# Moving a modulation matmul stage and re-tiling a depthwise convolution on VectorE

## The chip, the cores and the metric

One NeuronCore of one Trainium2 chip runs the whole program. The metric is the device time of one execution in microseconds, as the median of the runs. The work is spread over five engines that run side by side and meet at semaphores: TensorE (PE) multiplies matrices, VectorE (DVE), ScalarE (ACT) and GpSimd (POOL) work on tiles, and SyncE (SP) issues most loads.

## The reference

The reference is one step of a transformer-like layer over 1024 prompt tokens and 64 sample tokens (1088 rows, 1024 channels, float32). What matters here:

```
mod = silu(c) @ w_ada + b_ada                      # six vectors: sh1 sc1 g1 sh2 sc2 g2
h = rms_norm(x) * (1 + sc1) + sh1
a_in, b_in, q, k, v, qi, ki, wi, gl = split_cols(h @ w_in)
a = a_in[..., :1024] * sigmoid(a_in[..., 1024:])   # GLU
apad = concat([hist, a], axis=1)                   # 30 rows of history, zeros for the prompt
new_conv = apad[:, -30:]
a = depthwise causal conv of width 31 over apad, + b_dw
y_a = silu(layer_norm(a)) @ w_pa
...
x = x + g1 * (m @ w_o)
h2 = rms_norm(x) * (1 + sc2) + sh2
x = x + g2 * (square(relu(h2 @ w_1 + b_1)) @ w_2 + b_2)
```

Beside it stand a spatial gating branch (y_b) and a sparse attention branch (y_c), whose keys are picked with a threshold for each query: the 256th largest score, found by a binary search over the 31 bits of a float.

## The kernel before, in words

Activations lie transposed, with 128 channels of a tile on the partitions and the 1088 tokens (padded to 1092) along the row. Each product with a weight matrix is a run of GEMMs of 128 output channels. A float32 weight tile is split on POOL into a rounded part `whi` and a remainder `wlo` (`split_tile`, L515 and L518, 128x1024 each), and each GEMM (`gemm`, L1562 to L1571) is 72 matmuls of 364 columns in three float32r products. SP loads the raw tile (`load_w`, L426) once the split of two tiles before is done, POOL splits a tile once the GEMM of two tiles before has ended, PE starts a GEMM once its split is done. Each engine's program is written out by hand in one order; there is no scheduler, and an engine that waits holds up all that stands behind it.

The stages around the change, in PE's order, are: 8 query GEMMs; the index scores; 16 GLU GEMMs (value and gate of each of 8 channel tiles); 24 branch gate GEMMs; 8 GEMMs of u; then a join; then 8 GEMMs of v.

- **The rest of mod.** Four of the six vectors (32 tiles of 128 columns) are not needed before the join. Their weights are loaded into `wmod[0]` and `wmod[1]` and multiplied with the two columns of silu(c) by 8 matmuls of 2 columns each (`modulate`, L1585 to L1591), which write 64 columns of the PSUM tile `aux`. In the kernel before each of the 16 GLU GEMMs is followed by two such modulates.
- **The search.** DVE looks for the thresholds (L1241 to L1250) from the last score on, 31 rounds of seven counts and four small steps.
- **The convolution.** DVE then waits for all of mod, finishes it (`modulation`, L1254, and `b2g`, L1256) and runs the depthwise convolution, tile by tile (L1261 to L1288). Each tile is a row `apad[:, i]` of 30 + 1024 + 30 + 64 columns. It adds 31 taps, each as one instruction for the prompt's 1024 columns, accumulated in PSUM (`conv_p`, which is the whole of `aux`), and one for the sample's 64, accumulated in SBUF (`conv_s`, in stage 4 of `st`). The last tap writes the prompt's result straight into the row.
- **The others.** POOL forms the GLU product (L561, L563), and in the u stage it adds the conv rows and their squares into two sums (L580, two additions a tile), after ACT has squared the tile (L812). ACT's own wait for a conv tile stands in the same loop as the evacuation of the u GEMMs. POOL's split of the next u or v tile stands in a loop with the additions.
- **The join.** After the last u GEMM, PE waits for the eighth conv tile (`conv_ok`), for mod (`mod_ok` 4), transposes the conv tails (L1751), waits for POOL's sums (`c_add`) and forms the means of the layer norm (L1739). The v GEMMs follow it.

Of the kernel before, what the change touches and what calls it, by code (L numbers as in the profile page):

```python
# [15 lines left out]
ALU = mybir.AluOpType  # L16
# [111 lines left out]
def hybrid_stream_step(nc, x_prompt, x_sample, c_prompt, c_sample, cache_k, cache_v, cache_kidx, cache_conv,  # L128
# [4 lines left out]
    with ExitStack() as ctx:  # L133
# [269 lines left out]
        def _(sp):  # L403
# [42 lines left out]
            def load_wmod(i, j, half):  # L446

                if not isinstance(i, int) or i or j:
                    sp.wait_ge(ada_mm, 4 * i + (ADA1 + 2 * j + half - 1))
                sp.dma_start(wmod[half][:, :, :],  # L450
                             v_ada[:, :, bass.ds(4 * P * i + (MOD1 + 2 * j + half) * P, P)]).then_inc(wmod_ld[half], 16)

            def glu_pair(i):
# [6 lines left out]
            load_run(N_KV, win, 2 * NKV, C_K)  # L460
            load_run(N_Q, win, H, C_Q)
# [580 lines left out]
        def _(dve):  # L1042
# [210 lines left out]
            dve.wait_ge(ada_mm, ADA1 + MODS - MOD1)  # L1253
            modulation(aux[:, 0, 0:2 * (MODS - MOD1)], MOD1, MODS, 4, gain2, M_SC2, R_GN2)  # L1254
            for g in range(2):
                own.mark(nc.vector.tensor_tensor(b2g[:, g, :], mod[:, g, M_G2:M_G2 + KT], par[:, R_B2:R_B2 + KT], ALU.mult))  # L1256
            own.settle()

            conv_p, conv_s = aux[:, :, :].rearrange("p a n -> p (a n)"), st[:, 4, 0:DEC]
            pieces_in = ((conv_p, 0, SEQ), (conv_s, APW - HIST - DEC, APW - HIST))  # L1260
            with dve.Fori(0, KT) as i:  # L1261
                row = apad[:, bass.ds(i, 1), :].rearrange("p a n -> p (a n)")
                tap = wdwT[:, bass.ds(i, 1), :].rearrange("p a w -> p (a w)")

# [5 lines left out]
                for out, a, b in pieces_in:  # L1270
                    nc.vector.tensor_scalar(out, row[:, 1 + a:1 + b], tap[:, 1:2], par[:, bass.ds(i + R_BDW, 1)],
                                            ALU.mult, ALU.add).then_inc(conv_ch, 1)
# [240 lines left out]
        def _(pe):  # L1513
# [429 lines left out]
```

## Time and profile before

| | us |
|---|---|
| median of 3 runs (lowest, highest) | 2862.51 (2861.36, 2865.73) |
| the profiled execution's own time | 2862.51 |
| its span | 2860.7 |
| PE busy | 2570.1 (90%) |
| DVE busy | 1467.9 (51%) |
| POOL busy | 1166.1 (41%) |
| ACT busy | 536.4 (19%) |

The span is the time from the first to the last recorded instruction. Busy shares are means over stages that differ: the page's second part cuts the span into 40 slices of 71.5 us, and DVE is at 9 tenths of a slice through the search and the convolution (slices 7 to 16) though its mean is 51%. PE is at 9 there, and falls to 6 and 1 in the two slices from 1073 to 1216 us. What a DVE instruction costs there is therefore read from its own stage, not from the means.

### The profile page before, as it was taken

The page shows a single profiled execution, that of the slowest core. Times are in us where ns is not written, and L with a number is a line of the kernel's source. Part 1 is how long each engine was busy: PE and PEld are TensorE (multiplying, and loading weights), DVE is VectorE, ACT ScalarE, POOL GpSimd, SP SyncE. Part 2 cuts the span into 40 slices and gives each one's busy share as a digit, 9 for nine tenths or more (in the row PEclk, how much of TensorE's full clock was granted, in tenths as well). Part 3 has the DMA queues.
Part 4 walks back from the last instruction along what each step waited for, and adds up shares of the span by engine and source line. Part 5 has one row for each costly group of instructions (what it writes and reads, how often), then busy time and mean ns, then how long its engine had stood idle before and what let it go on. Part 6 is the DMA issues. An engine that isn't in the chain of part 4 may idle for free.

```text
span 2860.7 us, 37734 instructions
## 1 busy us (share of the span) xinstructions
PE 2570.1 (90%) x14370; PEld 2415.7 (84%) x14370; DVE 1467.9 (51%) x2141; ACT 536.4 (19%) x680; POOL 1166.1 (41%) x593
## 2 busy tenths in 40 slices
PE   7798879999999991685879999999599999999998
PEld 7698859999999991584535599999599999999998
DVE  1512279998999999797566512221532221122112
ACT  2213561111000020411254400000210001000101
POOL 3432302333333371391022256555555445544552
PEclk6799988999999996795599999999799999999999
DMA  7122203333222220211300056642001111111112
GB/s 259 33 55 63 90 10 89 88 88 88 91 91 91 91 91 30 74 44 56 102 23 15 20 184 205 199 150 86 23 26 49 52 37 40 48 51 37 40 44 81
DMA packets 258050, 217.08 MB, mean 76 GB/s; under 512 B 10529, under 2 KB 236931, under 8 KB 257725
## 3 DMA queue, kind: packets, MB, share of 16 engines
q1 hardware_dynamic: 222164, 127.29, 15.2%
q10 hardware_dynamic: 35817, 88.84, 9.0%
q8 instruction: 47, 0.77, 0.1%
q14 instruction: 22, 0.18, 0.0%
HBM read 163.90 MB, written 52.20 MB: 76 GB/s over the span
## 4 chain that ended last, share of the span: by engine, by line
PE 64%; DVE 16%; issue 14%; ACT 2%; DMA 2%; DVEq 1%; POOL 1%; SPq 0%; ACTq 0%; POOLq 0%
PE acc L1568 52%; DVE st L1276 2%; PE aux L1589 2%; PE acc L1843 2%; PE acc L1536 1%; DVE mx L1430 1%; DVE score L1196 1%; DVE st L1105 1%; PE acc L1794 1%; PE acc L1580 1%; PE acc L1818 1%; DVE aux L1276 1%; PE acc L1789 1%; DVE st L1426 1%; DVE probs L1426 1%
## 5 line engine op out<-in xcount | busy, mean ns | idle before, releaser
L1568 PE MATMUL acc<-xa,whi 128*128 128x364 f32 x4176 | 1061.8, 336 | 11.6 <-DVE st L1296 5.0
L1568 PEld LDWEIGHTS acc<-xa,whi 128*128 128x128 f32 x4176 | 762.7, 194 | 13.9 <-issue 12.2
L515 POOL TENSOR_TENSOR whi<-raw,one 128x1024 fp32r<-128x1024 f32 (+2 forms) x201 | 334.3, 1663 | 904.9 <-PE acc L1568 713.4
L1568 PE MATMUL acc<-xa,wlo 128*128 128x364 f32 x2088 | 700.5, 335 | 0.0
L1568 PE MATMUL acc<-xb,whi 128*128 128x364 f32 x2160 | 536.1, 329 | 2.9 <-POOL wlo L518 2.9
L518 POOL TENSOR_TENSOR wlo<-raw,whi 128x1024 fp32r<-128x1024 f32 (+2 forms) x201 | 433.0, 2154 | 15.8
L1568 PEld LDWEIGHTS acc<-xa,wlo 128*128 128x128 f32 x2088 | 404.2, 194 | 0.0
L1568 PE MATMUL acc<-xf,whi 128*128 128x364 f32 x1536 | 382.1, 330 | 6.3 <-issue 6.3
L1568 PEld LDWEIGHTS acc<-xb,whi 128*128 128x128 f32 x2160 | 384.2, 189 | 3.2 <-POOL wlo L518 3.2
L1568 PE MATMUL acc<-xb,wlo 128*128 128x364 f32 x1080 | 355.3, 329 | 0.0
L1276 DVE SCALAR_TENSOR_TENSOR aux<-apad,wdwT,aux 128x1024 f32<-128x1024 f32 x232 | 298.1, 1285 | 0.7 <-DVE st L1276 0.4
L1568 PEld LDWEIGHTS acc<-xf,whi 128*128 128x128 f32 x1536 | 273.0, 189 | 6.6 <-issue 6.6
L1568 PE MATMUL acc<-xf,wlo 128*128 128x364 f32 x768 | 252.5, 329 | 0.0
L1499 DVE SCALAR_TENSOR_TENSOR x1T<-acc,mod,x1T 128x728 f32<-128x728 f32 (+2 forms) x192 | 102.7, 590 | 274.7 <-PE acc L1568 274.7
L1487 DVE TENSOR_TENSOR st<-st 128x1092 f32<-128x1092 f32 x32 | 61.1, 1910 | 319.8 <-ACT st L1013 319.8
L1568 PEld LDWEIGHTS acc<-xb,wlo 128*128 128x128 f32 x1080 | 203.8, 189 | 0.0
L1231 DVE TENSOR_SCALAR_CACHE_REDUCE st<-score,s_cand 128x1024 f32<-128x1024 f32 (+6 forms) x217 | 176.2, 861 | 2.2
L1454 DVE TENSOR_TENSOR st<-acc,st 128x1092 f32<-128x1092 f32 x24 | 31.1, 1296 | 233.5 <-PE acc L1568 213.4
L1568 PEld LDWEIGHTS acc<-xf,wlo 128*128 128x128 f32 x768 | 145.1, 189 | 0.0
L1276 DVE SCALAR_TENSOR_TENSOR st<-apad,wdwT,st 128x64 f32<-128x64 f32 x232 | 133.1, 574 | 0.0
L1843 PE MATMUL acc<-ptb,vtok 128*128 128x512 f32 (+2 forms) x152 | 85.4, 646 | 26.7 <-DVE xa L1412 25.9
L1017 ACT ACTIVATE xf<-st 128x1092 fp32r<-128x1092 f32 x32 | 35.8, 1120 | 381.1 <-PE acc L1568 327.3
(254 smaller groups left out, 2625.5 us busy)
## 6 DMA issues: line engine op xcount, KB each, us to landing
raw<-in_w_in_dram SPq DMA_DIRECT2D x72, 512.0 KB, 3.7
wmod<-in_w_ada_dram SPq DMA_DIRECT2D x32, 512.0 KB, 4.5
raw<-in_w_dram SPq DMA_DIRECT2D x32, 512.0 KB, 4.1
raw<-in_w_dram SPq DMA_DIRECT2D x64, 256.0 KB, 2.7
gate_d<-st ACTq DMA_DIRECT2D x24, 546.0 KB, 2.8
st<-gate_d ACTq DMA_DIRECT2D x24, 546.0 KB, 4.8
m_d<-st ACTq DMA_DIRECT2D x16, 546.0 KB, 3.6
st<-m_d ACTq DMA_DIRECT2D x16, 546.0 KB, 5.7
```

The costliest lines, as they stand in the source:

```text
L515: nc.gpsimd.tensor_tensor(whi[:, s, 0:k, 0:m], part, one[:, 0:1].unsqueeze(2).broadcast_to([P, k, m]), ALU.mult).then_inc(w_hi, 1)
L518: nc.gpsimd.tensor_tensor(wlo[:, s, 0:k, 0:m], part, whi[:, s, 0:k, 0:m].bitcast(F32), ALU.subtract).then_inc(w_split, 1)
L1017: nc.scalar.activation(xf[:, 0, j, :], stage(2 + j % 2), ACT.Copy).then_inc(f_hi, 1)
L1231: nc.vector.tensor_scalar(st[0:rows(t), 4, first:first + WIDTH[t]], score_of(t), bar_of(u, t), float(short), ALU.is_ge, ALU.add, accum_out ...
L1276: nc.vector.scalar_tensor_tensor(out, row[:, w + a:w + b], tap[:, w:w + 1], out, ALU.mult, ALU.add).then_inc(conv_ch, 1)
L1426: nc.vector.scalar_tensor_tensor(part, bias_of(t), -float(2.0 ** (-8.0 * (i % H + 1) / H)), wide(i % 2, t), ALU.mult, ALU.add).then_inc(lg ...
L1454: ins = nc.vector.tensor_tensor(chunks(stage(j)), product((n + j) % 2), chunks(stage(j)), ALU.mult)
L1487: nc.vector.tensor_tensor(stage(2 + j % 2), stage(j % 2), stage(j % 2), ALU.mult).then_inc(f_ok, 1)
L1499: ins = nc.vector.scalar_tensor_tensor(row, part, mod[:, grp, M_G2 + j:M_G2 + j + 1], row, ALU.mult, ALU.add)
L1568: last = nc.tensor.matmul(acc[0:m, s, c, 0:CW], w[:, s, k, 0:m], x[:, half, k, CW * c:CW * (c + 1)], start=(k == 0 and p == 0), stop=(k == ...
L1589: last = nc.tensor.matmul(aux[:, 0, bass.ds(8 * i + (4 * j + 2 * half), 2)], wmod[half][:, k, :], cT[:, :, k], start=(k == 0), stop=(k == ...
L1843: nc.tensor.matmul(acc[:, 0, 2, 0:G * rows(t)], vtok[0:kr, kt, DH * n:DH * (n + 1)], ptb[0:kr, i % 3, 0:G * rows(t)], start=(b == 0), stop ...
```

## The change

Two things are moved and one is rewritten.

1. The 32 modulates no longer follow the GLU GEMMs in pairs. One follows each of the 24 gate and 8 u GEMMs; SP issues the loads of two weight tiles and then of two `wmod` tiles for each pair.
2. DVE runs the convolution right after the search, and finishes mod after the convolution.
3. The convolution of a tile runs over the whole row of 1118 output columns, in two halves of 559, with both accumulated in SBUF (stage 4 of `st`). It covers the 30 columns between prompt and sample as well, which nothing reads. The last tap no longer writes the row; a copy of 1024 columns does.

```diff
             load_run(N_KV, win, 2 * NKV, C_K)
             load_run(N_Q, win, H, C_Q)
+            with sp.Fori(0, KT) as i:
                 for j, col in enumerate((C_VAL, C_GATE)):
                     load_w(N_GLU + 2 * i + j, win[:, :, bass.ds(P * i + col, P)], (N_GLU + j) % 2)
-                    for half in range(2):
-                        load_wmod(i, j, half)
             sp.wait_ge(out_dma, 32)
-            glu_pair(0)
-            with sp.Fori(1, KT) as i:
-                glu_pair(i)
-            load_run(N_GATE, win, 3 * KT, C_GL)
-            load_run(N_U, win, KT, C_U)
+            gate_pair(0)
+            with sp.Fori(1, 3 * KT // 2) as i:
+                gate_pair(i)
...
@@ VectorE @@
-            dve.wait_ge(ada_mm, ADA1 + MODS - MOD1)
-            modulation(aux[:, 0, 0:2 * (MODS - MOD1)], MOD1, MODS, 4, gain2, M_SC2, R_GN2)
...
-            conv_p, conv_s = aux[:, :, :].rearrange("p a n -> p (a n)"), st[:, 4, 0:DEC]
-            pieces_in = ((conv_p, 0, SEQ), (conv_s, APW - HIST - DEC, APW - HIST))
             with dve.Fori(0, KT) as i:
...
+                conv = st[:, 4, 0:CONV_N]
+                halves = ((0, CONV_N // 2), (CONV_N // 2, CONV_N))
...
-                for m, w in enumerate(range(2, CONV_W)):
-                    for c, (out, a, b) in enumerate(pieces_in):
+                for m, w in enumerate(list(range(2, CONV_W)) + [0]):
+                    for c, (a, b) in enumerate(halves):
                         dve.wait_ge(conv_ch, 2 * CONV_W * i + (2 * m + c + 1))
-                        nc.vector.scalar_tensor_tensor(out, row[:, w + a:w + b], tap[:, w:w + 1], out,
+                        nc.vector.scalar_tensor_tensor(conv[:, a:b], row[:, w + a:w + b], tap[:, w:w + 1], conv[:, a:b],
                                                        ALU.mult, ALU.add).then_inc(conv_ch, 1)
...
+                nc.vector.tensor_scalar(row[:, 0:SEQ], conv[:, 0:SEQ], 1.0, None, ALU.mult)
...
+            dve.wait_ge(ada_mm, ADA1 + MODS - MOD1)
+            modulation(aux[:, 0, 0:2 * (MODS - MOD1)], MOD1, MODS, 4, gain2, M_SC2, R_GN2)
...
@@ TensorE @@
+            gemm_pairs(N_GLU, 2 * KT, xa, ev_act, N_GLU)
             pe.wait_ge(hist_ok, 1)
-            with pe.Fori(0, KT) as i:
-                for j in range(2):
-                    pe.wait_ge(ev_act, 2 * i + (N_GLU + j - 1))
-                    gemm(2 * i + (N_GLU + j), (N_GLU + j) % 2, xa)
-                    for half in range(2):
-                        modulate(i, j, half)
-            gemm_pairs(N_GATE, 4 * KT, xa, ev_act, N_GATE)
+            with pe.Fori(0, (N_VG - N_GATE) // 2) as i:
+                for j in range(2):
+                    pe.wait_ge(ev_act, 2 * i + (N_GATE + j - 1))
+                    gemm(2 * i + (N_GATE + j), (N_GATE + j) % 2, xa)
+                    modulate(i, j)
```

How the instructions stand on DVE at the end of the search (`s_cand` is its last result), before:

```order
L1250 TENSOR_TENSOR s_cand<-s_acc,s_flip 128x7
L1076 TENSOR_TENSOR mod<-aux,mod_b 128x32 x2
L1079 SCALAR_TENSOR_TENSOR gain_90<-mod,par 128x8 x2
L1256 TENSOR_TENSOR b2g<-mod,par 128x8 x2
...
L1271 TENSOR_SCALAR aux<-apad,wdwT,par 128x1024
L1271 TENSOR_SCALAR st<-apad,wdwT,par 128x64
```

and in the changed kernel, with its own line numbers:

```order
L1254 TENSOR_TENSOR s_cand<-s_acc,s_flip 128x7
...
L1269 TENSOR_SCALAR st<-apad,wdwT,par 128x559
L1269 TENSOR_SCALAR st<-apad,wdwT,par 128x559
...
L1274 SCALAR_TENSOR_TENSOR st<-apad,wdwT,st 128x559
```

The four small groups on `mod`, `gain` and `b2g` now stand behind the eighth conv tile, and the accumulator of every tap is `st` in SBUF, where it was `aux` in PSUM for 1024 of the columns.

On SP, at the seam between GLU tiles and the rest, the changed kernel has two raw tiles and then the two `wmod` tiles:

```order
L428 DMA raw<-in_w_in_dram 128x8x128 x2
L450 DMA wmod_83<-in_w_ada_dram 128x8x128
L450 DMA wmod_84<-in_w_ada_dram 128x8x128
```

where the kernel before had both `wmod` tiles behind each single raw tile of the GLU stage:

```order
L428 DMA raw<-in_w_in_dram 128x8x128
L450 DMA wmod_83<-in_w_ada_dram 128x8x128
L450 DMA wmod_84<-in_w_ada_dram 128x8x128
L428 DMA raw<-in_w_in_dram 128x8x128
```

So the load of a pair's first raw tile now stands behind a load of `wmod` that waits for the modulate of the tile just before it.

## Rows read from the trace of the kernel before

**Rows 1.** The waits of all engines: who waited for whom, total, times, longest.
```profile
PE aux L1751 <- DVE apad L1287: 71.7, 1, 71.7
```
**Rows 2.** Timeline at the join: start, duration, engine, line, tiles, idle before and releaser.
```profile
1156.16 3.69 PE L1751 MATMUL aux<-ident,ctail 128*30 128x128 f32 x16 [71.67 <-DVE apad L1287]
...
1162.59 6.51 PE L1739 MATMUL acc<-st,mean_d 128*128 128x364 f32 x12 [2.74 <-POOL st L580]
```
**Rows 3.** Timeline of DVE from the last search result to the first conv tile.
```profile
694.62 0.17 DVE L1250 TENSOR_TENSOR s_cand<-s_acc,s_flip 128x7 int32<-128x7 int32 x1 [0.21 <-DVE s_bit L1248]
699.96 0.29 DVE L1076 TENSOR_TENSOR mod<-aux,mod_b 128x32 f32<-128x32 f32 x2 [5.17 <-PE aux L1589]
...
703.83 0.35 DVE L1268 TENSOR_SCALAR ctail<-apad  x2 [0.52 <-POOL apad L563]
```
**Rows 4.** The chain of waits in the GLU stage: start, duration, piece.
```profile
439.94 3.47 PE aux L1589 x32
443.41 13.62 PE acc L1568 x72
```
**Rows 5.** Stretches: length, busy of PE, PEld, DVE, ACT, POOL, granted clock, DMA, GB/s.
```profile
445.00:447.00 2.00, 2.00 (x8) 2.00 (x8) 1.96 (x3) 0.00 (x0) 0.00 (x0) 0.50 0.92 270
704.00:758.00 54.00, 54.00 (x327) 54.00 (x326) 52.62 (x66) 4.34 (x4) 17.20 (x8) 1.00 0.25 81
```
**Rows 6.** Timeline of DVE, the starts of the first two rounds of the search.
```profile
430.64 0.23 DVE L1241 SCALAR_TENSOR_TENSOR s_cand<-s_acc,s_bit,s_flip 128x7 int32<-128x7 int32 x1 [0.21 <-DVE s_flip L1238]
...
437.69 0.23 DVE L1241 SCALAR_TENSOR_TENSOR s_cand<-s_acc,s_bit,s_flip 128x7 int32<-128x7 int32 x1 [0.39 <-DVE s_bit L1248]
```
**Rows 7.** POOL's groups by form, 425 to 695 us: busy, mean ns, idle before.
```profile
L518 POOL TENSOR_TENSOR wlo<-raw,whi 128x1024 fp32r<-128x1024 f32 x15 | 35.9, 2395 | 1.2
```
**Rows 8.** Timeline of DVE and POOL in the first conv tile.
```profile
713.28 0.28 DVE L1276 SCALAR_TENSOR_TENSOR st<-apad,wdwT,st 128x64 f32<-128x64 f32 x1
713.55 1.29 DVE L1276 SCALAR_TENSOR_TENSOR aux<-apad,wdwT,aux 128x1024 f32<-128x1024 f32 x1
713.62 1.90 POOL L515 TENSOR_TENSOR whi<-raw,one 128x1024 fp32r<-128x1024 f32 x1 [10.12 <-PE acc L1568]
714.75 0.84 DVE L1276 SCALAR_TENSOR_TENSOR st<-apad,wdwT,st 128x64 f32<-128x64 f32 x1
...
715.59 2.41 POOL L518 TENSOR_TENSOR wlo<-raw,whi 128x1024 fp32r<-128x1024 f32 x1
716.71 1.37 DVE L1276 SCALAR_TENSOR_TENSOR st<-apad,wdwT,st 128x64 f32<-128x64 f32 x1
```
**Rows 9.** DVE's groups by form, the whole span.
```profile
L1196 DVE SCALAR_TENSOR_TENSOR score<-st,wi,score 128x640 f32<-128x640 f32 x7 | 6.2, 884 | 0.9 <-ACT st L772 0.3
L1479 DVE TENSOR_SCALAR x1T<-x1T,b2g 128x1024 f32<-128x1024 f32 x8 | 5.9, 740 | 0.0
L1196 DVE SCALAR_TENSOR_TENSOR score<-st,wi,score 128x512 f32<-128x512 f32 x7 | 5.3, 752 | 0.7
```
**Rows 10.** Timeline of DVE from the first to the second conv tile.
```profile
757.06 0.19 DVE L1287 COPY apad<-st 128x64 f32 x1
758.14 0.35 DVE L1268 TENSOR_SCALAR ctail<-apad  x2 [0.89 <-DVE apad L1287]
```
**Rows 11.** Timeline of DVE and POOL just behind the join (layer norm of the conv rows).
```profile
1186.69 1.29 DVE L1322 TENSOR_TENSOR apad<-apad,st 128x1092 f32 x1
...
1188.21 2.84 POOL L515 TENSOR_TENSOR whi<-raw,one 128x1024 fp32r<-128x1024 f32 x1 [4.92 <-PE acc L1568]
1189.22 2.99 DVE L1322 TENSOR_TENSOR apad<-apad,st 128x1092 f32 x1
1191.14 3.33 POOL L518 TENSOR_TENSOR wlo<-raw,whi 128x1024 fp32r<-128x1024 f32 x1
...
1195.54 1.28 DVE L1322 TENSOR_TENSOR apad<-apad,st 128x1092 f32 x1
```
**Rows 12.** POOL's groups by form, 704 to 1086 us.
```profile
L580 POOL TENSOR_TENSOR st<-st,apad 128x1092 f32<-128x1092 f32 x6 | 15.3, 2545 | 0.5 <-issue 0.5
```

More of the change, by code:

```diff
@@ L444, in load_run, with load_wmod, gate_pair @@
                         load_w(n0 + 2 * i + j, view[:, :, bass.ds(2 * P * i + (col + P * j), P)], (n0 + j) % 2)
[L446 to L453, printed above, removed]
+            def load_wmod(i, j):
+                if not isinstance(i, int) or i:
+                    sp.wait_ge(ada_mm, 2 * i + (ADA1 + j - 1))
+                sp.dma_start(wmod[j][:, :, :], v_ada[:, :, bass.ds(2 * P * i + (MOD1 + j) * P, P)]).then_inc(wmod_ld[j], 16)
+            def gate_pair(i):
+                for j in range(2):
+                    load_w(N_GATE + 2 * i + j, win[:, :, bass.ds(2 * P * i + (C_GL + P * j), P)], (N_GATE + j) % 2)
+                for j in range(2):
+                    load_wmod(i, j)
+            load_run(N_KV, win, 2 * NKV, C_K)
+            load_run(N_Q, win, H, C_Q)
+            with sp.Fori(0, KT) as i:
                 for j, col in enumerate((C_VAL, C_GATE)):
                     load_w(N_GLU + 2 * i + j, win[:, :, bass.ds(P * i + col, P)], (N_GLU + j) % 2)
[L457 to L461 removed]
             sp.wait_ge(out_dma, 32)
[L463 to L467 removed]
+            gate_pair(0)
+            with sp.Fori(1, 3 * KT // 2) as i:
+                gate_pair(i)
+            with sp.Fori(0, KT // 2) as i:
+                for j in range(2):
+                    load_w(N_U + 2 * i + j, win[:, :, bass.ds(2 * P * i + (C_U + P * j), P)], (N_U + j) % 2)
+                for j in range(2):
+                    load_wmod(i + 3 * KT // 2, j)
             load_run(N_VG, win, KT, C_V)
@@ L1269, in _ @@
                                             row[:, a:a + HIST], 1.0, None, ALU.mult)
-                for out, a, b in pieces_in:
-                    nc.vector.tensor_scalar(out, row[:, 1 + a:1 + b], tap[:, 1:2], par[:, bass.ds(i + R_BDW, 1)],
+                for a, b in halves:
+                    nc.vector.tensor_scalar(conv[:, a:b], row[:, 1 + a:1 + b], tap[:, 1:2], par[:, bass.ds(i + R_BDW, 1)],
                                             ALU.mult, ALU.add).then_inc(conv_ch, 1)
-                for m, w in enumerate(range(2, CONV_W)):
-                    for c, (out, a, b) in enumerate(pieces_in):
+                for m, w in enumerate(list(range(2, CONV_W)) + [0]):
+                    for c, (a, b) in enumerate(halves):
@@ L1288, in _ @@
+                nc.vector.tensor_scalar(row[:, TOK:NT], conv[:, 0:NT - TOK], 0.0, None, ALU.mult)
+                nc.vector.tensor_copy(row[:, SEQ:TOK], conv[:, CONV_N - DEC:CONV_N]).then_inc(conv_ok, 1)
                 dve.wait_ge(conv_ok, i + 1)
+            dve.wait_ge(ada_mm, ADA1 + MODS - MOD1)
+            modulation(aux[:, 0, 0:2 * (MODS - MOD1)], MOD1, MODS, 4, gain2, M_SC2, R_GN2)
+            for g in range(2):
+                own.mark(nc.vector.tensor_tensor(b2g[:, g, :], mod[:, g, M_G2:M_G2 + KT], par[:, R_B2:R_B2 + KT], ALU.mult))
@@ L1583, in gemm_as_ready, with modulate @@
                 last.then_inc(prod, 1)
-            def modulate(i, j, half):
-                pe.wait_ge(wmod_ld[half], 32 * i + 16 * (j + 1))
+            def modulate(i, j):
+                pe.wait_ge(wmod_ld[j], 16 * i + 16)
                 for k in range(KT):
-                    last = nc.tensor.matmul(aux[:, 0, bass.ds(8 * i + (4 * j + 2 * half), 2)], wmod[half][:, k, :], cT[:, :, k],
+                    last = nc.tensor.matmul(aux[:, 0, bass.ds(4 * i + 2 * j, 2)], wmod[j][:, k, :], cT[:, :, k],
                                             start=(k == 0), stop=(k == KT - 1))
```

11 lines of the change are left out of this document (removed).

## The prediction

> **What bounds the kernel now.** I read the waits first, since PE is busy for 90% of the span and only its gaps can be won. The longest wait of PE on one other instruction is 71.7 us, once, for the eighth conv tile [rows 1]. The timeline at the join shows where: PE begins the transposes of the conv tails at 1156.16 after 71.67 us idle [rows 2], so its last u GEMM ended at 1084.5 and the convolution on DVE sets when the join opens. Behind the conv's end the way to the layer norm's means runs over ACT's square and POOL's two additions: PE's transposes end at 1156.16 + 3.69 = 1159.85, and the means start at 1162.59, released by POOL [rows 2]. So two numbers decide the change: when the convolution ends on DVE, against 1156.1 now, and whether PE is then still earlier. Everything behind the join is the same code on the same tiles, so I carry the shift of the join to the end one for one.
>
> DVE's way to that point is search, mod, convolution, without a pause but one of 5.17 us for the last modulate [rows 3]. The search starts its first round at 430.64 [rows 6] and ends at 694.8, the first conv tile starts at 703.83 [rows 3], and the convolution takes 1156.1 - 703.8 = 452.3 us.
>
> **Part 1, the modulates.** Two modulates take 3.47 us, a GLU GEMM 13.62 [rows 4]; in the gate stage 54 us hold 327 matmuls, so a GEMM of 72 takes 11.9 us [rows 5]. The difference of 1.7 us is the clock: behind the modulates of 2 columns the granted clock is 0.50, which is 1.2 GHz, and in the gate stage it is 1.00, 2.4 GHz [rows 5]. The first GLU GEMM ends at 439.94 [rows 4], so the 16 now end at 439.9 + 15 x 11.9 = 618.4. The 32 gate and u GEMMs then cost 11.9 + 1.74 each, if one modulate is too short to bring the clock down, and 1.7 more if it isn't: PE ends the u stage at 618.4 + 32 x 13.64 = 1055, or at 1109. Either is before the join as computed below, so this term is worth nothing by itself; PE only waits longer. SP's loads don't become late: the raw tile that stands behind the `wmod` load is issued at the start of a GEMM and its split may start only at that GEMM's end, 11.9 us later, and the two tiles of 524 KB take 3.9 us at the 270 GB/s of [rows 5].
>
> What it does change is POOL's rhythm. POOL's splits follow the GEMMs, and GLU GEMMs at 11.9 instead of 17.1 us bring more splits into the search.
>
> **Part 2, the search.** A clean round takes 437.69 - 430.64 = 7.05 us [rows 6], 31 of them 218.6 us. The search took 694.8 - 430.6 = 264.2, so 45.6 us are lost. What is lost lies on the steps of 7 columns: they have one input or two in SBUF, and they stand still while POOL runs a tile. In that time POOL ran 15 splits of two instructions [rows 7] and 7 GLU products: 37, so 1.23 us each. In the changed kernel it has 16 splits and 8 products by 618, and another split for each 13.6 us, 7 by 715: 54 instructions, 66 us. The search ends at 430.6 + 218.6 + 66 = 715. The wait for mod is gone and its small instructions are moved, so the first conv tile starts there at about 715.5: 11.7 us later than now, though three waits were taken away. The lower bound is a search as long as before, with the conv at 695; I take 715.5, since the count of POOL's instructions is the only thing in the row that explains the 45.6.
>
> **Part 3, the convolution, without POOL.** Now a pair of taps is 1024 columns into PSUM and 64 into SBUF: 713.28 to 714.75, 1.47 us [rows 8]. Thirty pairs are 44.1; with the first pair, the two copies, the tail rows and the gap of 0.89 between tiles [rows 10] a clean tile is about 47.6, eight are 381. So 452.3 - 381 = 71 us are lost to POOL.
>
> Changed, an instruction has 559 columns with three SBUF operands. The score sums on DVE are the same form in a stretch where POOL is idle: 752 ns for 512 columns and 884 for 640 [rows 9], so 800 for 559. Instructions overlap a little: one of 1.29 us at 713.55 is followed at 714.75 [rows 8], 0.09 earlier than its end. With 0.08 that is 0.72 a piece, 1.44 a pair, 43.2 for thirty. The first pair is a one-input form, which does 1024 columns in 740 ns [rows 9], so about 0.43 each, 0.86. The new copy of 1024 columns is of that form too: 0.66. With the gap, the tail rows and the two small copies, 1.9 together [rows 10], a tile is 46.6 and eight are 373. That is 8 less than the 381 of now: the 30 columns that nobody reads are paid by the 64-column instruction that is gone. The bounds: without the overlap each of 480 instructions takes 0.80, and the sum is 38 higher; below 0.72 I see no row.
>
> **Part 4, POOL against DVE.** This is the term that decides. The first row in question is what a split costs a conv tile now: the 64-column instruction takes 0.28 alone, 0.84 under `whi` and 1.37 under `wlo`, while the 1024-column one with its accumulator in PSUM takes 1.29 either way [rows 8]. A split costs DVE 0.56 + 1.09 = 1.65 us, of POOL's 1.90 + 2.41, because the long instruction runs on beside it. Thirty-two splits make 53 and the additions of the first seven tiles (14 of them) the other 18.
>
> The second row is what it costs when both inputs and the output are in SBUF, as all will be. Behind the join two such instructions of 1092 columns take 1189.22 - 1186.69 = 2.53 without POOL, and the next two, under one split, 1195.54 - 1189.22 = 6.32 [rows 11]: 3.79 us lost, nearly all of POOL's time. They take turns: DVE's 2.99 us instruction ends about 1.2 us after POOL's first, and POOL's 3.33 holds its own wait for DVE. An addition of 2.54 [rows 12] should cost 2.54 x 3.79 / 4.31 = 2.24; I take 2.35.
>
> How many fall into the convolution: POOL has 32 splits between the GLU loop and the second v tile, which its loops place ahead of the eighth conv tile as now. By 715.5 PE has done (715.5 - 618.4) / 13.64 = 7 GEMMs and POOL 7 of these, so 25 are left, at 3.79 = 95 us, and 14 additions at 2.35 = 33. The loss is 128 us where it was 71.
>
> The Trainium skill says the same thing as a rule (SBUF — State Buffer, section "SBUF: two separate sides"): VectorE with two SBUF inputs and GpSimd reading SBUF exclude each other on a shared pair of ports, the first one holding it for its whole instruction. By that rule the loss would be POOL's whole 4.31 us a split and 2.54 an addition, 25 x 4.31 + 14 x 2.54 = 143 us; the rows make it a little less, and I stay with them.
>
> **Part 5, mod behind the convolution.** By the timeline its instructions take 0.3 us each without POOL [rows 3], so some 1 us stands between the last conv tile and `mod_ok`, and PE's transposes end at about +4.7 us. POOL's additions end at +6.5 [rows 2] and still come last, so this costs nothing. If the additions got in its way it would be 1 to 2 us.
>
> **The sum.** The convolution ends at 715.5 + 373 + 128 = 1216.5, against 1156.1: 60.4 us later, of which 11.7 is the later start, -8 the clean convolution, and 57 POOL. The profiled execution took 2862.5 us (span 2860.7), which is the median of the runs, so the forecast is 2862.5 + 60.4 = 2923 us, slower by 2.1%.
>
> **Rivals.**
>
> - *DVE and POOL meet no more than now.* If a 559-column instruction lost to a split only what the 64-column one loses today, the loss would be 25 x 1.65 + 14 x 1.3 = 59 us, the join at 1147.5, the time 2854, faster by 0.3%. For it: the same opcode in the same loop, and the only difference is where the accumulator lies. It decides from the point where a split costs DVE under 2 us. Against it: the pair of rows behind the join shows 3.79 for two instructions of this kind [rows 11].
> - *The search isn't slowed.* The conv then starts at 695, with one or two splits more in it: 2862.5 + 60.4 - 20.5 + 6 = 2908. The loss per POOL instruction depends on how the small steps fall against the splits, which is chance.
> - *No overlap between the halves.* Two instructions of equal length in turn on one tile, each waiting for a semaphore of the one before last: 38 us more, 2961. For it: the 64-column instructions show no overlap (713.28 + 0.28 = 713.56) [rows 8]. Against it: the long ones do.
> - *PE becomes the bound.* Its u stage would have to end after 1216; at half clock after every modulate it ends at 1109. It can't, unless loads are late by 3 us a GEMM; then the time would be at 2930 and over.
> - *Two SBUF inputs run at half the rate.* The instruction would take 1.38 us, 480 of them 278 us more, and the time would be 3200. The score sums have exactly two such inputs and do 512 columns in 752 ns [rows 9], which leaves almost nothing of it. This is a point of the Trainium skill (Vector Engine (DVE) Microarchitecture Reference, section "Points that are easy to get wrong"), which the trace doesn't bear out here.
>
> **How the numbers follow.** The forecast with its own spread of 2900 to 2945 (28 splits or 22, 3.5 to 4.3 us each) has 0.62, the unslowed search 0.12, no overlap 0.12, DVE and POOL meeting no more than now 0.08, PE or loads 0.03, half rate 0.01, and 0.02 is left for what I don't see. A run of this kernel can be told from no change at about 0.2%, 5.7 us. Faster has the first rival, 0.08; same 0.03, for mixtures of it with a late search; slower 0.89. The range is 2890 to 2962: it takes in the unslowed search below and the missing overlap above, and leaves out the first rival.
>
> **What would show it.** The 559-column instruction at 0.80 us where POOL is idle, and at 2 to 3 us when it meets a split, twice a split; conv tiles of 58 to 63 us; the search ending at 705 to 720; PE's last u GEMM at 1055 to 1110 and a wait of PE for the conv of 105 to 160 us instead of 71.7; the granted clock of the GLU stage at 1.00. I am wrong if conv tiles take under 55 us (then the ports don't collide as behind the join), or if PE's idle time before the tail transposes is shorter than now.

## The result, and the profile after

| | before | after |
|---|---|---|
| median of 4 runs each, us | 2861.94 | 2968.45 |
| lowest to highest, us | 2861.14 to 2865.73 | 2963.05 to 2970.22 |
| span of the profiled execution, us | 2860.7 | 2964.3 |
| PE waits for the conv's end, us | 71.7 [rows 1] | none |
| PE waits for POOL's splits of gate and u weights | none | 185.6, 8 times |
| first conv tile to the last | 703.8 to 1156.1 | 677.6 to 1092.7 |
| PE starts the layer norm's means | 1162.59 [rows 2] | 1267.32 |

The ratio is 1.0366 (95% interval 1.0353 to 1.038): 106.5 us slower, where 60.4 were forecast. The time is 6.5 us above the range. The sign was right, but not the reason. The join is late by 1267.32 - 1162.59 = 104.7 us, so nearly the whole loss lies ahead of it, yet the convolution, which was to be late by 60 us, ends 63 us **earlier** than before. Line numbers of the changed kernel differ by a few: L1274 is the tap, L519 and L522 are the split's `whi` and `wlo`, L1566 the GEMM, L1587 the modulate, L584 POOL's additions, L1749 the transposes of the tails, L1737 the means.

The page after, its busy times, its chain by engine and one of its groups (busy, mean ns, idle before):

```profile
span 2964.3 us, 37748 instructions
PE 2556.6 (86%) x14370; PEld 2403.5 (81%) x14370; DVE 1416.6 (48%) x2149; ACT 536.7 (18%) x680; POOL 1438.2 (49%) x593
...
PE 67%; DVE 12%; POOL 11%; issue 5%; DMA 2%; ACT 2%; SPq 0%; DVEq 0%; ACTq 0%; POOLq 0%
...
L519 POOL TENSOR_TENSOR whi<-raw,one 128x1024 fp32r<-128x1024 f32 (+2 forms) x201 | 604.3, 3006 | 806.7 <-PE acc L1566 801.9
```

DVE is less busy than before (1467.9 us), PE has the same matmuls, and POOL has the same 593 instructions but 272 us more of them. Nearly all of it is in one line: the 201 `whi` took 334.3 us and now take 604.3. A share of 11% for POOL in the chain, where it was 1%, says that this is on the path. The waits (total, times, longest) name who is waited for:

```profile
PE acc L1566 <- POOL wlo L522: 189.1, 9, 26.2
...
DVE mod L1080 <- PE aux L1587: 167.0, 1, 167.0
```

Eight of the nine waits, 185.6 us, stand ahead of gate and u GEMMs; the ninth, 3.4 us at 2053, has its like in the kernel before (2.9 us). The second line is the reverse of [rows 1]: now DVE has done its tiles and waits for PE's last modulate. The groups of POOL from 677 to 1095 us show what became of the splits:

```profile
L519 POOL TENSOR_TENSOR whi<-raw,one 128x1024 fp32r<-128x1024 f32 x16 | 301.3, 18834 | 78.9 <-PE acc L1566 78.9
L522 POOL TENSOR_TENSOR wlo<-raw,whi 128x1024 fp32r<-128x1024 f32 x16 | 40.3, 2519 | 1.3
```

A `whi` lasts 18.8 us in the mean, where it takes 1.9 us. The timeline of the first conv tile shows that the mean hides two kinds:

```profile
684.77 38.78 POOL L519 TENSOR_TENSOR whi<-raw,one 128x1024 fp32r<-128x1024 f32 x1 [9.37 <-PE acc L1566]
718.87 2.92 DVE L1274 SCALAR_TENSOR_TENSOR st<-apad,wdwT,st 128x559 f32<-128x559 f32 x4
721.83 2.27 DVE L1277 TENSOR_SCALAR apad<-st 128x1024 f32 x1
723.63 2.67 POOL L522 TENSOR_TENSOR wlo<-raw,whi 128x1024 fp32r<-128x1024 f32 x1
...
726.26 1.91 POOL L519 TENSOR_TENSOR whi<-raw,one 128x1024 fp32r<-128x1024 f32 x1
726.35 0.97 PE L1566 MATMUL acc<-xa,whi 128*128 128x364 f32 x2 [26.23 <-POOL wlo L522]
```

POOL starts `whi` at 684.77, eight taps into the tile's 60, and ends it at 723.55, under the first instruction of another kind. The taps don't feel it: all 60 run 0.714 us apart. It is not a turn that POOL takes and DVE gives back; POOL gets none until the run of taps is over. The next split then goes through at once, in the copies between two tiles, and the one after falls into the next run of taps. DVE pays only there: the copy of 1024 columns takes 2.27 us, the one of 4 columns behind it 2.3, and the next tile's first pair 3.2. So PE gets weights for two GEMMs in a tile of 52 us instead of one in 13.75. In the chain of waits the eight tiles stand like a comb (start, duration, piece; three teeth and the end):

```profile
684.77 38.78 POOL whi L519
730.34 10.61 issue
740.98 34.88 POOL whi L519
...
792.76 35.42 POOL whi L519
...
1054.96 34.84 POOL whi L519
1092.60 14.07 PE acc L1566 x72
1108.34 12.07 PE acc L1566 x72
```

Of the 32 gate and u GEMMs 16 fall into the 415 us of convolution, and 12 are still to do behind it: 1092.6 to 1257.95. PE's stages as forecast would have ended at 1055, the last modulate included. With 185.6 us of waits, 15 us because the GEMM behind each wait takes 13.5 to 14.6 us and the others 12.2 (granted clock 0.81 in the 14 us from 726, behind a wait of 26 us), and 3.5 us because GEMM and modulate take 13.75 us for 13.64, they end at 1259.6.

### The profile page after: what moved, and what is told of

It reads as the page before. It is cut to its first block, busy times and chain, and to the rows that moved or that the text cites. A ratio compares the mean times of both kernels' runs of the same rounds, so it can differ in the third digit from the quotient of the medians.

```text
span 2964.3 us, 37748 instructions
## 1 busy us (share of the span) xinstructions
PE 2556.6 (86%) x14370; PEld 2403.5 (81%) x14370; DVE 1416.6 (48%) x2149; ACT 536.7 (18%) x680; POOL 1438.2 (49%) x593
## 4 chain that ended last, share of the span: by engine, by line
PE 67%; DVE 12%; POOL 11%; issue 5%; DMA 2%; ACT 2%; SPq 0%; DVEq 0%; ACTq 0%; POOLq 0%
PE acc L1566 57%; POOL whi L519 10%; PE acc L1841 2%; DVE mx L1428 1%; PE acc L1534 1%; DVE score L1200 1%; DVE st L1109 1%; DMA raw<-in_w_in_dram 1%; PE acc L1792 1%; PE acc L1578 1%; PE aux L1587 1%; PE acc L1816 1%; POOL wlo L522 1%; PE acc L1787 1%; DVE probs L1424 1%
## 5 line engine op out<-in xcount | busy, mean ns | idle before, releaser
L1566 PE MATMUL acc<-xa,whi 128*128 128x364 f32 x4176 | 1054.9, 334 | 196.9 <-POOL wlo L522 185.6
L519 POOL TENSOR_TENSOR whi<-raw,one 128x1024 fp32r<-128x1024 f32 (+2 forms) x201 | 604.3, 3006 | 806.7 <-PE acc L1566 801.9
L1566 PEld LDWEIGHTS acc<-xa,whi 128*128 128x128 f32 x4176 | 754.2, 192 | 199.9 <-POOL wlo L522 186.3
L1566 PE MATMUL acc<-xa,wlo 128*128 128x364 f32 x2088 | 694.5, 333 | 0.0
L1566 PE MATMUL acc<-xb,whi 128*128 128x364 f32 x2160 | 535.9, 329 | 3.4 <-POOL wlo L522 3.4
L522 POOL TENSOR_TENSOR wlo<-raw,whi 128x1024 fp32r<-128x1024 f32 (+2 forms) x201 | 435.0, 2164 | 15.7
L1566 PEld LDWEIGHTS acc<-xa,wlo 128*128 128x128 f32 x2088 | 400.1, 192 | 0.0
L1566 PE MATMUL acc<-xf,whi 128*128 128x364 f32 x1536 | 382.1, 330 | 6.3 <-issue 6.3
L1566 PEld LDWEIGHTS acc<-xb,whi 128*128 128x128 f32 x2160 | 384.0, 189 | 3.8 <-POOL wlo L522 3.8
L1566 PE MATMUL acc<-xb,wlo 128*128 128x364 f32 x1080 | 355.3, 329 | 0.0
L1274 DVE SCALAR_TENSOR_TENSOR st<-apad,wdwT,st 128x559 f32<-128x559 f32 x480 | 342.3, 789 | 0.0
L1566 PEld LDWEIGHTS acc<-xf,whi 128*128 128x128 f32 x1536 | 273.0, 189 | 6.6 <-issue 6.6
L1566 PE MATMUL acc<-xf,wlo 128*128 128x364 f32 x768 | 252.5, 329 | 0.0
L1566 PEld LDWEIGHTS acc<-xb,wlo 128*128 128x128 f32 x1080 | 203.7, 189 | 0.0
L1566 PEld LDWEIGHTS acc<-xf,wlo 128*128 128x128 f32 x768 | 145.1, 189 | 0.0
L617 POOL TENSOR_SCALAR st<-st,ri 128x128 f32<-128x128 f32 (+8 forms) x18 | 29.1, 1618 | 192.1 <-DVE ri L1402 192.1
L795 ACT ACTIVATE st<-acc 128x1092 f32<-128x1092 f32 x24 | 26.0, 1082 | 504.3 <-PE acc L1566 504.3
```

The costliest lines, as they stand in the source:

```text
L519: nc.gpsimd.tensor_tensor(whi[:, s, 0:k, 0:m], part, one[:, 0:1].unsqueeze(2).broadcast_to([P, k, m]), ALU.mult).then_inc(w_hi, 1)
L522: nc.gpsimd.tensor_tensor(wlo[:, s, 0:k, 0:m], part, whi[:, s, 0:k, 0:m].bitcast(F32), ALU.subtract).then_inc(w_split, 1)
L1274: nc.vector.scalar_tensor_tensor(conv[:, a:b], row[:, w + a:w + b], tap[:, w:w + 1], conv[:, a:b], ALU.mult, ALU.add).then_inc(conv_ch, 1)
L1566: last = nc.tensor.matmul(acc[0:m, s, c, 0:CW], w[:, s, k, 0:m], x[:, half, k, CW * c:CW * (c + 1)], start=(k == 0 and p == 0), stop=(k == ...
```

## The experiments

The start of the convolution lies anywhere from 669.7 to 680.5 us in the twelve profiles of the changed kernel and of its edits that have the same search (e2_conv_alone and e7_same_alu are edits of the kernel before), so differences of a few us between single kernels say little; the lengths of `whi` do.

Theory **G**: what keeps POOL out is that DVE's instructions follow each other without a gap; a gap lets it in. The rivals come one by one below. All kernels are edits of the changed one unless said. Ratios with an interval are of 4 runs; the others are one run beside a kernel-before median of 2863.7 to 2864.3.

### e1_gap: a wait for the instruction just before

```
-    dve.wait_ge(conv_ch, 2 * CONV_W * i + (2 * m + c + 1))
+    dve.wait_ge(conv_ch, 2 * CONV_W * i + (2 * m + c + 2))
```

> The changed kernel, but each tap instruction of the convolution also waits for the one just before it (the other half), so that VectorE has a short gap after every instruction. In the changed kernel POOL's whi stood still for 35 to 39 us in each conv tile, until the tile's last tap. Theory G (POOL gets the shared SBUF ports only where VectorE's next instruction isn't already there when one ends): POOL gets in after one VectorE instruction, whi is at most 3 us long, PE's u stage isn't starved, and the convolution, 422 us clean (0.82 us an instruction) and about 136 us of POOL, ends near 1235: time about 2941 us. Theory P (VectorE's instructions with two SBUF inputs have priority over POOL, gap or not): whi stays at 38 to 42 us in each tile, the conv ends near 1146 and 12 GEMMs are left behind it: about 3018 us.

Measured: 3002.63 us. The timeline where a split meets the taps (DVE's rows, then POOL's):

```profile
727.98 0.80 DVE L1274 SCALAR_TENSOR_TENSOR st<-apad,wdwT,st 128x559 f32<-128x559 f32 x1 [0.15 <-DVE st L1274]
728.96 2.17 DVE L1274 SCALAR_TENSOR_TENSOR st<-apad,wdwT,st 128x559 f32<-128x559 f32 x1 [0.18 <-DVE st L1274]
...
728.48 2.04 POOL L519 TENSOR_TENSOR whi<-raw,one 128x1024 fp32r<-128x1024 f32 x1 [9.01 <-PE acc L1566]
```

The mechanism is G's: POOL waits for one instruction at most, and DVE loses a turn. The 28 `whi` of the convolution take 2.16 us in the mean, and the waits in the middle of each tile are gone. PE waits 179.5 us for DVE at the join, and 53.0 once, at 1099, for a split that stands behind POOL's addition of a late conv tile. The time is 62 us off, since I had reckoned a gap at 0.03 us, as it is behind the join, and it is 0.15 to 0.18: taps stand 0.97 us apart and the convolution itself became the bound.

### e2_conv_alone: only the new convolution

The kernel before, with its modulates in the GLU stage and mod ahead of the convolution, and only the tap loop of the change.

> The kernel before with the new convolution alone (two halves of 559 columns in SBUF); the modulates stay behind the GLU GEMMs. If the loss of the change is POOL standing still during conv tiles: two splits a tile instead of four or five, 15 GEMMs left when the conv ends at about 1122, u stage over at about 1300, time about 3000 us, slower than the changed kernel. If instead the moved modulates with their loads are what starves PE, this one keeps POOL's rhythm: about 2938 us by the turns of the prediction, or less.

Measured: 3022.37 us. The stalls are there, eight `whi` of 34.45 to 36.16 us, and PE waits for `wlo`:

```profile
PE acc L1562 <- POOL wlo L518: 211.1, 9, 27.1
```

So the stalls need no moved modulates, and the new convolution alone costs 158 us.

### e3_move_alone: only the modulates

The modulates follow the gate and u GEMMs, mod comes behind the convolution, and the taps are those of before, in PSUM. For this the 64 columns of the modulates go to free columns of the GEMM's own PSUM tile, ahead of each GEMM, as the convolution has `aux`.

> The other part alone: modulates with the gate and u GEMMs and mod finished behind the convolution, but the convolution as in the kernel before (1024 columns in PSUM, 64 in SBUF). Its 32 modulates stand just ahead of their GEMMs and write spare columns 448 to 479 of the third bank of each GEMM's own accumulator, since aux is taken. If the convolution's accumulator is the whole loss, the search ends at about 677 as in the changed kernel, the conv takes 381 us clean and 28 splits x 1.65 + 18 us of POOL, ends at about 1122, PE's u stage at about 1060, and the join is 34 us earlier than in the kernel before: about 2829 us, faster by 1.2%. If the moved modulates cost something themselves (late loads, the clock), it is 2860 or more.

Measured: 2832.38 us (2827.96 to 2835.31), ratio 0.9891 (0.9874 to 0.9907), 32 us faster. The group of POOL's `whi` from 677 to 1130 us, and then the transposes:

```profile
L519 POOL TENSOR_TENSOR whi<-raw,one 128x1024 fp32r<-128x1024 f32 x28 | 53.0, 1892 | 220.6 <-PE acc L1584 220.6
...
1122.76 3.36 PE L1767 MATMUL aux<-ident,ctail 128*30 128x128 f32 x16 [64.79 <-DVE mod L1294]
```

No `whi` is held up beside taps whose accumulator lies in PSUM. The transposes answer to the first of [rows 2], 33.4 us earlier. The change holds one half that gains 32 us and one that costs more than four times as much. The conv starts at 672.2 instead of 703.8, and that is the gain.

### e4_one_wide: one tap instruction of 1118 columns

```
-    halves = ((0, CONV_N // 2), (CONV_N // 2, CONV_N))
+    halves = ((0, CONV_N),)
```

> The changed kernel with one instruction of 1118 columns for each tap instead of two of 559, all in SBUF; each depends on the one before, so there is a gap after each. Theory G: 1.41 us an instruction, POOL takes turns with them, whi under 4 us, conv from 677 to about 677 + 364 + 136 = 1177, time about 2884 to 2890 us. Theory P (priority whatever the gap): whi stands still for 35 us a tile as in the changed kernel, about 2960 us.

Measured: 2902.28 us. With a single chain each instruction needs the one before, so the gap is there, and it is 0.18 us again; the mean `whi` of the convolution is 2.30 us. Its 240 gaps are 43 us, and PE waits 136.4 us for DVE. The time is 12 us over the range expected, which had a gap of 0.03 us in its 1.41 us an instruction.

### e7_same_alu: another operation behind the join

In the kernel before, `ALU.mult` of L1324, the second of the two instructions of [rows 11], becomes `ALU.subtract`. Its result differs; only its time counts. Rival **O**: behind the join POOL got in because two instructions with different operations alternate.

> The kernel before, but in the layer norm of the conv rows behind the join the multiplication by the root is a subtraction too (the output of that branch is not the reference's), so that sixteen TENSOR_TENSOR subtractions stand in a row. Theory O: POOL's first whi there stands still until the run is over, 6 to 12 us instead of 2.84. Theory G or a theory of the waits: 2.8 us as before. Time of the whole 2863 to 2875 us.

Measured: 2862.95 us, and the row that answers to the `whi` of [rows 11] (2.84 us):

```profile
1188.70 2.86 POOL L515 TENSOR_TENSOR whi<-raw,one 128x1024 fp32r<-128x1024 f32 x1 [4.89 <-PE acc L1568]
```

So it wasn't the change of operation that let POOL in there. Whether it would open a run of sixty, no run shows: here POOL asks only five instructions into the run, and it will turn out below that so early it gets in anyway.

### e6_immediate: a constant as the tap's factor

```
-    nc.vector.scalar_tensor_tensor(..., tap[:, w:w + 1], conv[:, a:b],
+    nc.vector.scalar_tensor_tensor(..., 0.125, conv[:, a:b],
```

It leaves out the tap weights. Rival **S**: the third SBUF operand holds POOL off.

> The changed kernel with the constant 0.125 as factor of every tap in place of the weight, which is read from SBUF as a column (the conv is not the reference's). The instructions behind the join have no such column either, and let POOL in. Theory G: no change, whi stands still for 33 to 38 us a tile; instructions are about 0.06 us shorter, tiles about 48 us, time about 2970 us, since fewer splits fall into the gaps in the same time or as many. Theory S (the fetch of the next instruction's column of weights keeps the ports): whi under 3 us, time near 2900 us.

Measured: 2939.19 us, 31 us under what I expected, with stalls of 30.9 to 35.1 us; PE waits 159.1 us for `wlo`. S falls. The instruction is shorter, 729 ns for 789, so the runs and the stalls are.

### e5_two_opcodes and e10_all_tt: the kind of instruction

In e5_two_opcodes the second half's taps are plain `tensor_tensor` additions and the first half's stay as they are; in e10_all_tt all 60 are additions. Both leave the weights out of those taps. The rival here is O in its other sense, the instruction's kind.

> The changed kernel, but the second half's taps are plain additions (TENSOR_TENSOR of row and conv, the tap's weight left out, so the conv is not the reference's); the first half's stay SCALAR_TENSOR_TENSOR. No gap is added. Theory G (only a gap between two VectorE instructions lets POOL in): POOL's whi still stands still for 33 to 38 us a tile, time about 2960 us. Theory O (a run of the same instruction is what keeps the ports; behind the join, where a multiplication and a subtraction took turns, POOL got in without a gap): whi under 3 us, conv tiles of 57 to 62 us, time about 2900 to 2930 us.

> The changed kernel with all 60 taps of a tile as plain additions (TENSOR_TENSOR, weights left out, the conv not the reference's), each overlapping the one before as in the changed kernel. When every second instruction was one, POOL got in. Theory Q (it is the opcode: a run of SCALAR_TENSOR_TENSOR keeps the ports, TENSOR_TENSOR gives them up at its end): whi under 3 us, conv tiles about 56 us, time about 2870 us. Theory R (only a change of opcode or a gap lets POOL in): whi stands still for 33 us a tile, time about 2950 us.

Measured: 2874.94 and 2929.18 us, 25 us under the range of O and 21 under R's figure; the stalls tell the theories apart. First e5_two_opcodes where a split comes (DVE's rows, then POOL's), then the first `whi` that meets e10_all_tt's taps:

```profile
697.46 0.72 DVE L1275 TENSOR_TENSOR st<-apad,st 128x559 f32<-128x559 f32 x1
698.11 2.43 DVE L1278 SCALAR_TENSOR_TENSOR st<-apad,wdwT,st 128x559 f32<-128x559 f32 x1
700.46 2.94 DVE L1275 TENSOR_TENSOR st<-apad,st 128x559 f32<-128x559 f32 x1
703.32 0.79 DVE L1278 SCALAR_TENSOR_TENSOR st<-apad,wdwT,st 128x559 f32<-128x559 f32 x1
...
697.99 1.95 POOL L519 TENSOR_TENSOR whi<-raw,one 128x1024 fp32r<-128x1024 f32 x1 [8.59 <-PE acc L1570]
```

```profile
683.88 31.84 POOL L519 TENSOR_TENSOR whi<-raw,one 128x1024 fp32r<-128x1024 f32 x1 [9.29 <-PE acc L1566]
```

This refutes G as I had it: in e5_two_opcodes there is no gap (each instruction starts before the last has ended), and POOL gets in at once. A run of either kind alone keeps it out. So a change of kind does what a gap does. e5_two_opcodes is also the kernel that the prediction described, with pairs of taps 1.36 us apart for 1.44: DVE and POOL take turns.

### e11_rare_gap, e12_gap_mid, e13_gap_first: how long a run it takes

A gap ahead of every 8th instruction; ahead of the 21st and 41st tap alone; ahead of the first tap alone. The edit is the same, the last of them being

```
+    dve.wait_ge(conv_ch, 2 * CONV_W * i + (2 * m + c + 1 + (m == 0 and c == 0)))
```

Theory **N**: POOL gets in while the run without gap is still short, and no longer from some count on. Rival **F**: what counts is how the run began, whether its first instruction had to wait.

> The changed kernel with a gap on every eighth instruction of the convolution only (every fourth pair's first waits for the instruction just before it). Theory G: POOL gets in at each gap, so whi and wlo each take up to 5.7 us longer than alone and never more, PE is hardly starved, conv tiles about 61 us, time about 2905 us. If one gap isn't enough (several in a row are needed), whi still stands still for most of a tile and the time is about 2965 us.

> The changed kernel with a gap at two places of a tile only: before the 21st and the 41st tap instruction. With a gap on every eighth, POOL got in everywhere, also between two instructions without a gap, so a gap is not the door itself. Theory N (POOL is kept out once a run without a gap is longer than some 8 instructions): requests early in a run get in within 0.7 us, later ones wait until the next gap, 14 us at most; time 2900 to 2935 us. Theory F (what matters is how the run begins: the first tap instruction overlapping the one-input instruction before it): the first run of a tile keeps POOL out until the gap, the second and third don't.

> The changed kernel with one gap in a tile, ahead of the first tap instruction. Theory F: POOL gets in everywhere, whi under 3 us, time about 2900 us. Theory N: as the changed kernel, whi stands still for about 35 us a tile, time about 2968 us.

Measured: 2901.13, 2890.31 and 2969.12 us. e12_gap_mid (DVE, then POOL), and then e13_gap_first:

```profile
681.88 14.33 DVE L1274 SCALAR_TENSOR_TENSOR st<-apad,wdwT,st 128x559 f32<-128x559 f32 x20
696.39 20.20 DVE L1274 SCALAR_TENSOR_TENSOR st<-apad,wdwT,st 128x559 f32<-128x559 f32 x18 [0.18 <-DVE st L1274]
...
687.64 10.31 POOL L519 TENSOR_TENSOR whi<-raw,one 128x1024 fp32r<-128x1024 f32 x1 [9.37 <-PE acc L1566]
698.04 2.77 POOL L522 TENSOR_TENSOR wlo<-raw,whi 128x1024 fp32r<-128x1024 f32 x1
701.40 2.48 POOL L519 TENSOR_TENSOR whi<-raw,one 128x1024 fp32r<-128x1024 f32 x1 [0.59 <-PE acc L1566]
```

```profile
682.10 42.80 DVE L1274 SCALAR_TENSOR_TENSOR st<-apad,wdwT,st 128x559 f32<-128x559 f32 x60 [0.20 <-DVE st L1269]
...
687.58 39.07 POOL L519 TENSOR_TENSOR whi<-raw,one 128x1024 fp32r<-128x1024 f32 x1 [9.37 <-PE acc L1566]
```

e11_rare_gap came as expected. e12_gap_mid is 10 us under its range, e13_gap_first 1 us from N's figure.

In e12_gap_mid POOL asks at 687.64, 8 instructions into the run (5.76 us / 0.714), and waits for the gap at 696.39: 8.4 us over its 1.9. At 701.40, right behind its own last turn, it waits 0.6. I placed all 27 `whi` recorded from 677 to 1095 by how long DVE had then run without a gap or a turn of POOL's. Of the 15 asked for up to 6.2 instructions in, 14 waited 0.6 us at most and one 10.9. Of the 12 asked for 7.4 to 12.6 in, ten waited 1.8 to 8.4 us, each until DVE's next gap or the tile's last tap. The other two waited not at all, but they met no run: one came at 908.21, inside the gap from 908.14 to 908.32, the other at 866.95, behind a tile's last tap. So the count has one exception, at 4.5 instructions, that I can't explain.

In e11_rare_gap, where no run is longer than 8, all 27 waited under 1 us (the group from 677 to 1095 us):

```profile
L519 POOL TENSOR_TENSOR whi<-raw,one 128x1024 fp32r<-128x1024 f32 x27 | 59.2, 2192 | 193.4 <-PE acc L1566 193.4
```

POOL gets in between gapless instructions too, which G had not allowed and from which N was formed. In e13_gap_first a gap at the run's beginning alone changes nothing, the stall is 39.07 us. F falls, N stands. What it is in the chip that counts is not shown. Whether it is instructions or time isn't either, since I changed no width with the count. One row speaks for instructions: behind the join, POOL gets its turn though it asks at 1188.21, 6.6 us but only five instructions after the run's start:

```profile
1181.61 1.30 DVE L1322 TENSOR_TENSOR apad<-apad,st 128x1092 f32 x1 [0.32 <-DVE st L1088]
```

In the changed kernel 5.8 us and eight instructions were already too late. But behind the join every second instruction starts 0.03 us after the end of the one before, and that may count as a gap.

### e8_phases and e9_unrolled: a version that beats both

With the accumulators back in PSUM POOL doesn't meet them. e8_phases is e3_move_alone with the prompt's 1024 columns as two halves of 512 in two PSUM banks, all their taps first, and the sample's 31 small taps behind them in two chains in SBUF. e9_unrolled is the same with the eight tiles written out:

```
-    with dve.Fori(0, KT) as i:
+    for i in range(KT):
```

> The part with the modulates (as in the run that moves them alone), with a convolution that keeps POOL's ports free longer: for each tile first all 62 instructions of the prompt, in two halves of 512 columns accumulated in the two PSUM banks, then the sample's 31 of 64 columns in SBUF in two interleaved chains. The prompt's 1.33 us a tap meets no split at all, the sample's 8.7 us at most one or two: tiles of about 53 us instead of 56.4, the join about 25 us earlier, time about 2808 us against 2832. Rival: halves of 512 in PSUM cost more than 0.67 us each in turn (a dispatch or PSUM cost for short instructions, 0.75 us), and it is 2832 to 2850 us.

> The run with the convolution in two phases, with its eight tiles written out one after the other instead of a loop. There each turn of the loop cost 3.9 us on VectorE for which nothing was waited for (0.9 us in the shorter loop before), and tiles took 53.7 us. If that time is the loop's own (fetching its code again), it goes: tiles of about 50 us, the join about 28 us earlier, time about 2801 us. If not, 2828 us as before.

Measured: e8_phases 2828.43 us (ratio 0.9874, 0.9858 to 0.9891), e9_unrolled **2796.3 us** (2795.26 to 2801.59; ratio 0.9766, 0.9749 to 0.9784). e8_phases misses 2808 by 20 us; its timeline and then e9_unrolled's at the same place, the start of the second tile, say most of why:

```profile
733.65 0.35 DVE L1266 TENSOR_SCALAR ctail<-apad  x2 [3.92 <-issue]
```

```profile
722.87 0.22 DVE L1293 TENSOR_TENSOR apad<-st 128x64 f32<-128x64 f32 x1
723.12 0.27 DVE L1266 TENSOR_SCALAR ctail<-apad 128x30 f32<-128x30 f32 x2
...
1090.26 3.67 PE L1775 MATMUL aux<-ident,ctail 128*30 128x128 f32 x16 [32.50 <-DVE mod L1302]
```

The tap instructions ran as expected (512 columns 0.66 us apart), but between two tiles the loop had 3.3 to 3.9 us of idle time, 23.9 us in seven turns, where it had 0.8 to 0.9 a turn [rows 10]. Written out, the gap is gone, and the convolution ends 30.3 us earlier. The gaps are 23.9 of it. The convolution also starts 7.4 us earlier, as the search ends earlier, which nothing in the edit explains, and 1 us is lost again. That the engine loads its code again at each turn is likely but not shown: the page of e8_phases has 59 packets on the instruction queue q14, that of e9_unrolled 27, that of the changed kernel 22. PE now waits 32.5 us at the join, for 71.7 before.

## Why the prediction was right or wrong

**What bounds, and the carrying over, right.** The join decided, and its shift of 104.7 us came out as 106.5 at the end. But of the two numbers that the prediction named for it, the second decided: whether PE is still earlier than the convolution. It was not.

**Part 1, right.** The first `gate` work follows at 617.7 (forecast 618.4). One modulate doesn't bring the clock down: the stretch of a gate GEMM and its modulate (length, busy of PE, PEld, DVE, ACT, POOL, granted clock, DMA, GB/s) has 1.00, that is 2.4 GHz, and splits follow 13.75 us apart.

```profile
645.00:657.00 12.00, 12.00 (x73) 12.00 (x74) 10.92 (x33) 0.00 (x0) 2.82 (x2) 1.00 0.66 178
...
677.00:1092.00 415.00, 229.97 (x1383) 229.29 (x1381) 408.42 (x536) 17.31 (x16) 336.55 (x30) 0.76 0.22 62
```

"PE ends the u stage at ... 1055" failed only through Part 4, as the second row shows: PE is busy for 230 of 415 us.

**Part 2, wrong by 38 us.** "37, so 1.23 us each" made the search end at 715; it ended at 677.2. The loss was 246.5 - 218.6 = 27.9 us over 20 splits and 8 GLU products, 48 POOL instructions by the prediction's count: 0.58 each, for 1.23. The price seems not to be one of an instruction, but of how rounds and splits fell: before, splits came 17.1 us apart and rounds locked to them, two a split (31 rounds are 15.5 x 17.1 = 265); after, 11.96 apart with three rounds in two splits (31 / 3 x 23.9 = 247), and the last six rounds, with splits 13.75 apart, lost nothing. This I read from the starts of both and tested by no run. The rival "the search isn't slowed" had the right sign, and I gave it 0.12; the prediction itself called what decides it chance.

**Part 3, right.** Sixty taps without POOL take 721.80 - 679.00 = 42.8 us, for 43.2. An instruction takes 789 ns. The rivals of missing overlap and half rate are out.

**Part 4, the step that failed.** "They take turns" was read from [rows 11], where two instructions met one split. There POOL asked five instructions into the run. In a run of 60, once it is some eight instructions long, the turns stop: a `whi` that is asked for there takes 34.8 to 38.8 us in place of 1.9, and PE waits 185.6 us for the splits. On DVE the loss to POOL was not 128 us but 415.1 - 373 = 42. The price itself was right: e5_two_opcodes, where turns are taken, has 494.3 us of convolution (670.0 to 1164.3) and 8 x 44.2 = 354 without POOL (pairs 1.36 apart, and 3.4 for the rest of a tile), so 140 lost, and 28 splits x 3.79 + 14 additions x 2.35 are 139. What was wrong is who waits, and with it Part 1's "this term is worth nothing by itself; PE only waits longer". With Part 2 put right alone the forecast would have been 2923 - 38 + 3 x 3.79 = 2896; the failed step is worth the other 72 us. The two errors had opposite signs, so it is luck that the total comes nearer than its parts.

The Trainium skill (SBUF — State Buffer, section "SBUF: two separate sides") lets the first of the two engines hold the ports for its whole instruction while the other blocks fully. The runs agree on the blocking: the taps lost nothing, 0.714 us apart throughout, while POOL stood. They don't agree on its length. With one tap of 0.79 us as the instruction that holds, POOL's wait would be 0.8 us at most, by an estimate; measured, it was up to 37 us, over some 50 instructions, and the measurement decides.

**Part 5, nearly.** mod behind the convolution cost 1.2 us and not nothing: DVE's `gain` and `b2g` ran into POOL's split and its addition (the timeline after the last modulate; idle before in brackets), the copies for the transposes came late, and the means start 7.65 us after it; before, 6.4 from the transposes' start.

```profile
1259.67 0.29 DVE L1080 TENSOR_TENSOR mod<-aux,mod_b 128x32 f32<-128x32 f32 x2 [167.00 <-PE aux L1587]
1259.99 2.41 DVE L1083 SCALAR_TENSOR_TENSOR gain<-mod,par 128x8 f32<-128x8 f32 x2
1262.32 2.53 DVE L1286 TENSOR_TENSOR b2g<-mod,par 128x8 f32<-128x8 f32 x2
1265.49 1.89 PE L1749 MATMUL aux<-ident,ctail 128*30 128x128 f32 x8 [3.88 <-DVE st L1311]
1267.32 5.62 PE L1737 MATMUL acc<-st,mean_d 128*128 128x364 f32 x12
```

**The rivals.** "PE becomes the bound. ... It can't, unless loads are late by 3 us a GEMM", at 0.03, is what happened: a GEMM's weights were late, by 12 us a GEMM over the 16 of the convolution (415 / 16 - 13.75), and not by DMA but by the split. I had the place and looked for its cause in one engine alone. "At 2930 and over" was its price, without working; the range rested on the price of the likeliest case. Of the signs I named for being wrong, both came: tiles of 52.3 us, under 55, and no wait for the conv.

## What to carry to other kernels

When two engines share a port, ask for each which of them is late when it loses, and what hangs behind the loser; one pair of rows shows a turn, not what a run of sixty does. Before a long run of VectorE instructions with both inputs in SBUF is placed beside GpSimd work that feeds TensorE, keep the accumulator in PSUM: the three kernels that beat the one before all do. Breaking the run every few instructions (a gap of 0.18 us, or two kinds in turn without a gap) lets GpSimd in, but VectorE then pays for the turns, and those kernels took 2875 to 3003 us, more than the 2864 of the kernel before. And split a change that has two halves: here the half that moved the modulates was worth 32 us, hidden under the other's loss of 136 to 158.

## What was not expected of the hardware

- A run of VectorE instructions of one kind, with two SBUF inputs, without gap, keeps GpSimd from its SBUF tile from about the eighth instruction on: a `whi` of 1.9 us took up to 39.1. A gap of 0.15 to 0.18 us or another kind of instruction lets it in.
- A wait for the instruction just before costs VectorE 0.15 to 0.18 us between these taps, and 0.03 between the two `tensor_tensor` behind the join; a wait for the one before that costs nothing.
- A turn of VectorE's hardware loop had 0.8 to 0.9 us of idle time with 36, 66 or 67 instructions in it and 3.3 to 3.9 with 97; written out, it had none.
